# A chunked RWKV-7 recurrence in front of an expert stage: its 64x64 products woven in pairs between projection blocks

**Trace summary.** The page is one execution under the profiler, slowest core; times in us unless marked ns, Lnnn a source line. Parts: engine busy times, 40 slices in busy tenths (PEclk is TensorE's granted clock), DMA queues, the critical chain, the costliest instruction groups (busy, mean ns, idle before and its releaser), DMA issues.

```text
span 1350.6 us, 22390 instructions
## 1 busy us (share of the span) xinstructions
PE 1256.0 (93%) x9961; PEld 667.8 (49%) x9961; DVE 327.5 (24%) x557; ACT 215.2 (16%) x341; POOL 61.4 (5%) x34
## 2 busy tenths in 40 slices
PE   6999999999999999999899899989989989989996
PEld 5888888899954333433333333333333333333332
DVE  1114484145534111211111111111211111211112
ACT  4121131143212100100001110000110000110001
POOL 0000000065311000000000000000000000000000
PEclk9999999999998999999999999999999999999999
DMA  9333353211196999999999999999999999999993
GB/s 304 130 125 125 129 183 125 78 57 26 32 413 255 430 428 436 428 432 431 427 430 434 433 428 432 427 431 430 434 431 433 428 428 429 437 427 432 432 429 143
DMA packets 43007, 449.74 MB, mean 333 GB/s; under 512 B 5264, under 2 KB 6544, under 8 KB 26480
## 3 DMA queue, kind: packets, MB, share of 16 engines
q1 hardware_dynamic: 39680, 445.58, 78.7%
q10 hardware_dynamic: 3280, 3.43, 0.9%
HBM read 447.95 MB, written 1.05 MB: 332 GB/s over the span
## 4 chain that ended last, share of the span: by engine, by line
PE 66%; DMA 30%; DVE 2%; ACT 1%; issue 1%; ACTq 0%; SPq 0%; DVEq 0%
DMA ring<-in_exp_w 30%; PE ps L701 20%; PE ps L407 17%; PE ps L736 10%; PE ps L474 5%; PE ps L667 3%; PE ps L658 2%; PE ps L590 2%; PE ps L476 1%; PE ps L490 1%; PE ps L714 1%; PE ps L691 1%; DVE work L1307 1%; PE ps L723 1%; PE ps L439 1%
## 5 line engine op out<-in xcount | busy, mean ns | idle before, releaser
L701 PE MATMUL ps<-ring,work 128*64 128x512 f32 x2048 | 471.4, 616 | 48.3 <-DMA ring<-in_exp_w 48.3
L701 PEld LDWEIGHTS ps<-ring,work 128*64 128x64 f32 x2048 | 150.9, 141 | 351.6 <-issue 276.2
L407 PE MATMUL ps<-work,ring 128*128 128x256 f32 (+1 forms) x1120 | 235.0, 380 | 0.6 <-ACT work L767 0.6
L736 PE MATMUL ps<-ring,work 128*64 128x512 f32 x1024 | 225.1, 592 | 0.0
L407 PEld LDWEIGHTS ps<-work,ring 128*128 128x128 f32 (+1 forms) x1120 | 201.6, 185 | 33.7 <-issue 5.0
L1296 DVE TENSOR_SCALAR work<-ps 128x512 f32<-128x512 f32 x32 | 22.1, 692 | 500.5 <-PE ps L701 500.5
L935 ACT ACTIVATE work<-work 128x512 f32<-128x512 f32 x32 | 20.1, 630 | 734.7 <-DVE work L1296 734.7
L736 PEld LDWEIGHTS ps<-ring,work 128*64 128x64 f32 x1024 | 72.4, 136 | 129.6 <-issue 129.6
L1312 DVE COPY work<-ps 128x512 f32<-128x512 f32 x32 | 22.1, 692 | 208.2 <-PE ps L736 208.2
L667 PE MATMUL ps<-work 64*128 64x512 f32 x264 | 65.6, 615 | 0.8 <-DVE work L1312 0.8
L658 PEld LDWEIGHTS ps<-sel,work 128*128 128x128 bf16 x1536 | 53.7, 118 | 24.3 <-issue 24.3
(11 more groups left out here) (228 smaller groups left out, 785.1 us busy)
## 6 DMA issues: line engine op xcount, KB each, us to landing
ring<-in_exp_w SPq DMA_DIRECT2D x64, 4096.0 KB, 29.2
ring<-in_exp_w SPq DMA_DIRECT2D x64, 2048.0 KB, 30.1
ring<-in_w_in SPq DMA_DIRECT2D x16, 2048.0 KB, 7.7
ring<-in_w_out SPq DMA_DIRECT2D x2, 2048.0 KB, 8.6
ring<-in_w_in SPq DMA_DIRECT2D x1, 1152.0 KB, 8.6
work<-in_x SPq DMA_DIRECT2D x2, 512.0 KB, 4.1
work<-in_x ACTq DMA_DIRECT2D x2, 512.0 KB, 4.1
out<-work SPq DMA_DIRECT2D x2, 512.0 KB, 2.7
```

Source lines behind the costliest of these rows:

```text
L407: last = mm(ps[b % 4][width * g:width * g + width, 0:T], chunk(n)[:, k, c0:c0 + width], XN[:, k, :], start=k == 0, stop=k == KT - 1)
L701: last = mm(ps[4 + part][64 * half:64 * half + 64, :], xe[:, k * CAP:(k + 1) * CAP], ring[:, slot(u, k), part * D + half * 512:part * D + ...
L736: last = mm(ps[7][64 * half:64 * half + 64, :], lhs, ring[:, slot(u, 8 + j), i * D + half * 512:i * D + half * 512 + 512], start=False, st ...
```

**Timings so far.**

| what | value |
|---|---|
| time, median of 3 runs | 1351.99 us (1351.64 to 1354.59) |
| profiled execution | 1352.39 us, span 1350.6 us |
| PE busy | 1256.0 us, 93% |
| DVE, ACT, POOL busy | 327.5, 215.2, 61.4 us |
| mean DMA rate | 333 GB/s; 427 to 437 GB/s in most slices of the expert stage |
| chain by line | expert weights 30%, L701 20%, L407 17%, L736 10%, L474 5% |

**Reference program.**

```python
xn = rmsnorm(x, norm_mix_g)
p = xn @ w_in                       # 1024 x 8480: conv gb, gc, xin | r, k, v, lora 288 | gate_conv, gate_rwkv
y_conv = gb * conv3(gc * xin)       # short causal convolution per channel
# RWKV-7, 16 heads of 64; r, k, v, decay w, rate a from token-shifted p; kk = normalized k * k_k
for t in range(256):                # state S is 64 x 64 per head
    S = S * w[t] - (S @ kk[t]) (kk[t] * a[t])^T + v[t] k[t]^T
    y[t] = S @ r[t]
y_rwkv = (groupnorm(y) * ln_g + ln_b + bonus(r, k, r_k) * v) * g
h = x + (sigmoid(gate_conv) * y_conv + sigmoid(gate_rwkv) * y_rwkv) @ w_out
hn = rmsnorm(h)                     # then top 4 of 32 experts: clamped SwiGLU, 1024 -> 2048 -> 1024
out = rmsnorm(h + moe(hn))
```

**Modification.** The order of the blocks is K, R, V, gate of the RWKV branch, and then the convolution's four parts interleaved per pair of feature tiles, so that each later feature tile is finished by VectorE as it comes. The first 19 blocks use four PSUM banks, the later ones two; the six other banks serve the recurrence, which begins after block 30 and runs in short lists between the blocks. A list issues its units interleaved: the second unit of a pair takes its operands so that it uses the row and column halves that the first doesn't (`swap`). Chunks 0, 1 and 2 go through their first part together, chunk 3 follows. Turning is now a product with an identity and goes as a whole unit. The mean of the group norm is taken out by turning V with a centring matrix in place of an identity, and the running state is added by a product with an identity (`s_keep`). The bias splits of the experts move to the front. The last units of chunk 3 stand behind the last block.

```diff
-        for c0 in (COL_K, COL_R, COL_V, COL_GC, COL_XIN, COL_GB, COL_GATE_CONV, COL_GATE_RWKV):
-            stream += [(w_in, c0, CHUNK), (w_in, c0 + CHUNK, CHUNK)]
+        for c0 in (COL_K, COL_R, COL_V, COL_GATE_RWKV):
+            stream += [((c0, CHUNK),), ((c0 + CHUNK, CHUNK),)]
+        for m in range(0, KT, 2):
+            for pair in ((COL_GC, COL_XIN), (COL_GB, COL_GATE_CONV)):
+                stream += [tuple((c0 + m * P, 2 * P) for c0 in pair)]
...
-        LOADS = [n % 3 for n in range(NIN)] + [0, 1]
+        LOADS = [0, 1, 2, 0, 1, 2, 0] + [1, 0] * 6
...
+        N_SHIFT, N_FIRST = 27, 19
...
+        def bank_of(b):
+
+            return ps[b % 4 if b < N_FIRST else b % 2]
...
-            def product(bank, lhs, rhs, opens=None, closes=None):
+            def go(*units):
 
                 for m in range(KT):
                     for q in range(2):
...
+                        for bank, a, b_, swap, opens, closes, done in units:
+                            o = ps[bank][rows(q ^ swap), cols(m)]
+                            if opens is None:
+                                last = mm(o, a(q, m), b_(q, m), start=True, stop=True)
+                            else:
+                                last = mm(o, a(q, m), b_(q, m), start=opens and m == 0, stop=closes, skip_group_check=True)
+                            if m == KT - 1 and q == 1:
+                                last.then_inc(done, 1)
...
+            project(30)
+            go(upper(0))
+            go(lower(0))
+            project(31)
+            go(f_rb(0), upper(1))
+            go(lower(1))
+            project(32)
...
+            project(33)
+            go(f_rk(0), series(0, 0))
+            go(series(1, 0), f_rb(2))
+            go(square(2), f_rk(1))
+            go(turn_v(0), series(0, 1))
+            go(f_ak(2))
+            go(series(2, 0), turn_v(1))
...
+            project(56)
+            project(57)
...
+            project(66)
+            go(turn_y(2))
+            go(u_product(3))
+            go(y_state(3))
+            go(y_u(3))
...
             pe.wait_ge(merged, 2)
             out_product(0, 0, 0, 8).then_inc(wout_done, 1)
-            turn_y(2)
-            out_product(0, 1, 0)
-            turn_y(3)
-            out_product(0, 1, 4).then_inc(wout_done, 1)
+            go(turn_y(3))
+            out_product(0, 1, 0, 8).then_inc(wout_done, 1)
...
-            link(nc.vector.reciprocal(flat(i_TMP), flat(i_TMP)))
+            for i in range(2):
+                nc.vector.reciprocal(flat(i_TMP)[:, 512 * i:512 * i + 512], flat(i_TMP)[:, 512 * i:512 * i + 512])
+            shift(18)
+            for i in range(2, 4):
+                last = nc.vector.reciprocal(flat(i_TMP)[:, 512 * i:512 * i + 512], flat(i_TMP)[:, 512 * i:512 * i + 512])
```

More of the change, by code:

```diff
@@ L164, in build @@
         act_step = sem("act_step")
[L165 to L168, removed]
+        pe_e = [sem(f"pe_e{i}") for i in range(NCH)]
+        pe_f = [sem(f"pe_f{i}") for i in range(NCH)]
+        dve_e = [sem(f"dve_e{i}") for i in range(NCH)]
+        dve_f = [sem(f"dve_f{i}") for i in range(NCH)]
+        act_e = [sem(f"act_e{i}") for i in range(NCH)]
+        act_f = [sem(f"act_f{i}") for i in range(NCH)]
+        e1_made = [sem(f"e1_made{i}") for i in range(NCH)]
+        z_opened = sem("z_opened")
+        y_opened = sem("y_opened")
+        y_carried = sem("y_carried")
+        s_opened = sem("s_opened")
+        s_kept = sem("s_kept")
         z_done = sem("z_done")
@@ L229, in chunk_in @@
         def chunk_in(n):
-            return slot_in[2 * LOADS[n]], 16 * LOADS[0:n + 1].count(LOADS[n])
+            parts = [len(stream[i]) if i < NIN else 1 for i in range(n + 1) if LOADS[i] == LOADS[n]]
+            return slot_in[2 * LOADS[n]], 16 * sum(parts)
         def buffer_before(n):
@@ L238, in build, with block_of, copies @@
         blocks = [(0, 0, P), (0, P, P), (0, 2 * P, 32)]
-        for n in range(1, NIN):
+        kinds = [("shifted", b) for b in range(27)]
+        for n in range(1, 9):
             blocks += [(n, i * P, P) for i in range(CHUNK // P)]
-        N_SHIFT = 27
+        kinds += [("gate_rwkv", m) for m in range(KT)]
+        for n in range(9, NIN):
+            m0 = (n - 9) // 2 * 2
+            for m in range(2):
+                for half in range(2):
+                    blocks += [(n, 2 * P * half + m * P, P)]
+                    kinds += [((("gc", "xin"), ("gb", "gate_conv"))[n % 2 == 0][half], m0 + m)]
+        N_SHIFT, N_FIRST = 27, 19
+        u_mix, scr = flat(i_G2)[:, 1536:1792], flat(i_G2)[:, 1792:2048]
+        def bank_of(b):
+            return ps[b % 4 if b < N_FIRST else b % 2]
+        def block_of(kind, m):
+            return kinds.index((kind, m))
+        def copies(kind, m):
+            return {"gate_rwkv": m, "gc": KT + 4 * (m // 2) + m % 2, "gate_conv": KT + 4 * (m // 2) + 2 + m % 2}[kind] + 1
         def blocks_until(n):
             return max(i for i, blk in enumerate(blocks) if blk[0] == n) + 1
-        NPE, ND, NA = 21, 15, 13
+        BANK_A, BANK_B = (2, 4, 6, 2), (3, 5, 7, 3)
+        Z, U, S_, Y_, TURN_Y = 4, 5, 6, 7, (2, 3, 2, 3)
+        MERGE_AT = ((0, 0, 0), (1, 1, 1), (0, 1, 0), (0, 1, 0))
         def flat_ring(i):
@@ L321, in _ @@
             sp.dma_start(par[:], params).then_inc(const_in, 16)
-            for n, (w, c0, width) in enumerate(stream):
+            for n in range(NIN + 2):
                 if n >= 3:
@@ L336, in _ @@
                                      tails[:, :, g, :]).then_inc(lora_in, 16)
+                if n == 2:
+                    for s in range(3):
+                        sp.dma_start(b1f[E * s:E * s + E, :], exp_b1[0]).then_inc(b1_in, 16)
+                    for s in range(3):
+                        sp.dma_start(b2f[E * s:E * s + E, :], exp_b2[0]).then_inc(b2_in, 16)
             def load_expert(e, it, u):
@@ L440, in head_sums, with bonus_sums @@
                 last.then_inc(pe_sum, 1)
[L442 to L454, removed]
+            for b in range(N_FIRST):
+                project(b)
+                if 3 <= b < 11:
+                    decay_and_iclr(b - 3)
+                if b == 12:
+                    pe.wait_ge(lora_copied, 2 * KT)
                     pe.wait_ge(dve_step, 1)
                     head_sums(flat(i_TMP), (4, 5, 6, 7))
-                if i == N_SHIFT + 23:
-                    pe.wait_ge(dve_step, 4)
-                    head_sums(flat(i_BON), (4, 5, 6, 7))
+                if b in (15, 16):
+                    gate_lora(4 * (b - 15))
+            def bonus_sums():
+                pe.wait_ge(lora_copied, 3 * KT)
+                pe.wait_ge(dve_step, 5)
+                head_sums(flat(i_BON), (4, 5, 6, 7))
             rows = lambda q: slice(HEAD * q, HEAD * q + HEAD)
@@ L479, in turn @@
[L479 to L491, removed]
@@ L493, in _ @@
-            heads = lambda t, c: (lambda q, m: t[rows(q), m, toks(c)])
-            mat = lambda t: (lambda q, m: t[rows(q), cols(m)])
-            state = lambda c: (lambda q, m: st[rows(q), c % 2, m, :])
[L497 to L517, removed]
-                    pe.wait_ge(dve_step, 6)
[L519 to L530, removed]
-                        turn_apart((B[p], X[p]), heads(src, c)).then_inc(pe_l[p], 1)
-                for lv in range(3):
-                    for p, c in enumerate(chunks):
-                        pe.wait_ge(dve_l[p], n_d + 9 + 2 * lv)
-                        if lv == 0:
-                            pe.wait_ge(act_l[p], n_a + 7)
-                        turn_apart((A[p], X[p]), mat(mE[c])).then_inc(pe_l[p], 1)
-                        product(B[p], mat(mL[p]), mat(mE[c])).then_inc(pe_l[p], 1)
-                    for p, c in enumerate(chunks):
-                        pe.wait_ge(act_l[p], n_a + 9 + 2 * lv)
-                        pe.wait_ge(dve_l[p], n_d + 10 + 2 * lv)
-                        product(A[p], mat(mPT[p]), mat(mP[p])).then_inc(pe_l[p], 1)
@@ new lines, in whole, with lane_free @@
+            def whole(bank, a, b_, swap, done):
+                return bank, a, b_, swap, None, None, done
+            heads = lambda t, c, swap=0: (lambda q, m: t[rows(q ^ swap), m, toks(c)])
+            mat = lambda t, swap=0: (lambda q, m: t[rows(q ^ swap), cols(m)])
+            state = lambda c: (lambda q, m: st[rows(q), c % 2, m, :])
+            const = lambda name, swap=0: (lambda q, m: C(name, 64)[rows(q ^ swap)])
+            def lane_free(c):
+                if c == 0:
+                    pe.wait_ge(dve_step, 4)
+                elif c < 3:
+                    pe.wait_ge(hs_copied, 2 * c)
+                else:
+                    pe.wait_ge(dve_e[0], 11)
@@ new lines, in upper, with lower, factor @@
+            def upper(c):
+                lane_free(c)
+                return whole(BANK_A[c], heads(AA, c), heads(KK, c), 0, pe_e[c])
+            def lower(c):
+                lane_free(c)
```

(339 more changed lines are left out.)

556 lines of the change are left out of this document (326 added, 230 removed).

**Effect.** New time over old: 0.9954, so close to no change.

The changed kernel takes 1346.82 us (1346.58 to 1347.86, 6 runs) beside 1352.91 us (1351.64 to 1354.59, 6 runs) of the kernel before: ratio 0.9954, 95% interval 0.9942 to 0.9966. That is 6.1 us less, where 22 us were forecast. The profiled execution has a span of 1344.7 us.

A forecast was written before the change was run, and what follows sets the result against it. TensorE was taken to bound the whole part changed: 105.5 us of recurrence less 67 for pairs and lone units, 10.5 for excursions and 6 for VectorE stalls saves 22 us, giving 1330 us, range 1315 to 1368.

The forecast's parts named there:

- Four quadrants run at once: Recurrence: a unit uses two quadrants of four; if four run as well, a pair takes about 1.0 us.
- The rival: Recurrence: weight loads set the rate, a pair takes 2.0 us, 51 us come back, about 1381 us; slower given 0.28.
- 51 pairs at about 1.0 us each: Recurrence: units moved into 51 pairs and 16 lone units, a pair at about 1.0 us, the recurrence 67 us.
- 6 us of waits for VectorE: Projection blocks left with two banks: VectorE's long operations, such as a 6.5 us reciprocal in halves, stall TensorE some 6 us.
- An excursion from blocks to a list and back: Recurrence lists between projection blocks: each excursion costs about 0.4 us, 27 of them 10.5 us.
- The expert stage did shift by what the front gave up: Expert stage: should start earlier by as much as the front part gives up.
- One reading: Recurrence of the kernel before: 105.5 us holding 116 units, each taking 0.93 to 1.08 us.
- pairs and lone units: Recurrence: 51 pairs and 16 lone units, 67 us in place of 105.5 us.

**Why the prediction was wrong in size.**

The forecast was 22 us saved; 6.1 us were.

**Four quadrants run at once.** The prediction said that a pair of 64x64 units, each on two of the four quadrants (64 rows by 64 columns) of TensorE's array, takes as long as one unit. It does: two pairs take 2.02 to 2.04 us in the changed kernel, 0.51 us a unit, where a unit took 0.93 us before. With the units of each pair issued one behind the other, and nothing else changed, the kernel took 1372.2 us instead of 1346.8. The rival, that weight loads would set a pair's time at 2.0 us, fell with it. Pairing is the main cause of the gain: without it the rest of the change would have cost some 20 us (1372.2 us beside 1352.4 us of the kernel before in the same series), with it 6.1 us are saved.

**The step that failed: "51 pairs at about 1.0 us each", wherever they stand.** That price holds only for short lists between projection blocks. In the long run, 12 pairs and a lone unit between blocks 33 and 34, TensorE stood idle 9.7 of 23.5 us, in the middle of units, with 126 to 128 matmul instructions from one gap to the next. Six 16 KB packets of instructions arrived there. The run went at 0.94 us a unit, the rate of the kernel before, and with the pairs taken apart it still took 23.48 us. The gaps stayed behind the same matmul instructions of the run (the 278th, 404th, 531st, 658th and 785th) when the pairs were taken apart and when VectorE's work ahead of the recurrence was put in another order: they are tied to the program's instructions, not to another engine. Sixteen independent extra pairs in one row showed the limit bare: 128 matmuls each 3.74 us, 1375.4 us for the kernel, against 1367.4 us with the same pairs between blocks. So instructions reached TensorE more slowly than four quadrants used them, and this run gave back what pairing earns; the block behind it, at a granted clock of 0.68, took 5.33 us instead of 3.65. Together that is 11.4 us that had no term in the sum.

By the Trainium skill, "Advanced Engine Details and Errata", section ISA Cache, instructions are held in cache lines of 16 KB, 256 instructions each; it says "Only 2 cache lines!", beside a size of 128 KB for TensorE. The packets of 16 KB and the bursts of 128 matmuls with 128 weight loads agree with the line's size, and the 199 matmuls with their loads, 398 instructions, that the extra row ran before its first gap agree with two lines and not with 128 KB. The 3.74 us between lines is this case's measurement.

**The term that was too small: 6 us of waits for VectorE,** put down for the blocks being left with two banks. Ahead of the recurrence the changed kernel lost 13.9 us. Its part up to the end of block 30 took 140.2 us (18.02 to 158.24); the same work in the kernel before, 136.7 us for 35 blocks less four of 3.45 us plus one head sum of 3.43 us, comes to 126.3 us. Of the loss, 7.6 us were TensorE waiting for banks that VectorE released late, because two reciprocals of 3.3 us stood in front of each of two releases, and with two banks a block waits for the release of the one two before it; 3.9 us were blocks at the lower clock beside and behind those waits (5.41 us for one, 19.22 us for five that take 17.25); the remaining 2.4 us hold two waits for ScalarE of 0.9 and 0.8 us, the rest is not itemized. With the four reciprocals placed one by one between releases, same work, the kernel took 1341.07 us.

**What was about right.** An excursion from blocks to a list and back was priced at 0.4 us and came to 0.34: from 158.24 to 329.28 us there are 171.0 us, less 26 blocks (89.8), 51 pairs and 11 lone units (61 us, at 0.99 us a pair, by 199 instructions in 3.07 us in the extra row, and 0.93 us a unit), 9.7 idle and 1.7 for the clock leaves 8.9 us for 26 excursions. The expert stage did shift by what the front gave up: the first output product began 4.05 us earlier (368.49 instead of 372.54), the first expert 4.5 us, the end 5.9 us in the two profiled executions. Of the 1.4 us in between, 1.0 us is the first expert's first matmul, 14.78 us at a granted clock of 0.94 instead of 15.76 us at 0.88.

One reading was too coarse, without harm to the sum: of the 116 units of the kernel before, said to take 0.93 to 1.08 us each, the 24 that turn by transposing took 0.57 us. As whole products they have 32 instructions in place of 16. From the chain of the kernel before:

```profile
301.89 0.57 PE ps L490 x16
```

**The sum again, with measured terms.** The recurrence took 105.5 us before (267.07 to 372.54). Against that stand 65.5 us for pairs and lone units (67 forecast), 8.9 for excursions (10.5), 11.4 for instructions and the clock behind them (none), 13.9 ahead of the recurrence (6) and 1.6 for a later first block (none): 101.3 us, 4.2 saved in the front where 22 were forecast. The 11.4 us and the 7.9 us by which the waits were too small come to 19.3 us and the later first block to 1.6; pairs and excursions, 3.1 us cheaper than forecast, give part of it back, which leaves the 17.8 us of difference.

The first block starts at 18.02 instead of 16.45 us, because three loads for the router and the norm ahead of the experts were moved: ScalarE now issues them ahead of the square root that the norm of the input waits for, where the kernel before issued them at 267 us. They take 0.45, 0.67 and 0.50 us, one behind the other from 8.94 us on, and the table load behind them starts at 10.64 us instead of 8.95.

**What stays open.** Two blocks put into the long run did not help: 1350.5 us. They let some 250 matmuls pass without a gap, but the end of the first one released a 2 MB weight load into the run, and a gap of 3.79 us followed while an instruction packet came 6 us after the last. Whether the weights delayed it was not tested by itself, nor why that kernel's median lies some 3 us higher when its profiled execution shows no such loss behind 40 us. Single runs scatter by as much: nine of 13 runs of the kernel before took 1351.5 to 1353.0 us and four 1354.3 to 1355.5 us. Why instructions come no faster than one packet each 3.74 us is open too; the runs show the rate, not its cause.

**What to carry to other kernels.**

Price a dense stream of small matmuls twice: by columns and by instructions. Here 128 matmuls with their loads had to come in every 3.74 us, so four-quadrant pairs (1.0 us for 64 matmuls) paid in full only two at a time with 3.65 us blocks of 16 long matmuls between them (four at a time already stopped for 0.95 us); in a row they ran no faster than two quadrants. Idle time labelled "issue" in the middle of a unit, at even distances in instructions and at places that stay put when the waits change, is the sign. And when blocks go from four banks to two, every long VectorE operation ahead of a bank's release has to be cut or moved first: the same 13 us of reciprocals cost 5.8 us less when split between releases.

**What was not expected of the hardware.**

- TensorE's instructions came as 16 KB packets; in a run without other traffic one per 3.74 us fed 128 matmuls and their weight loads. A row of independent pairs ran 199 matmuls before its first gap.
- 64x64 float32 matmuls in four quadrants followed each other every 15.8 ns (128 in 2.02 us), weight loads included, against 29 ns in two (192 in 5.60 us, in the kernel before).
- A granted clock of 0.68 to 0.69 followed or lay beside idle stretches of TensorE of a few microseconds: 5.41 us for a block right after a wait of 3.35 us, 5.33 us behind the long run of gaps, which take 3.45 to 3.65 us at the full clock. Behind a wait of only 2.7 us five blocks still took 19.22 us in one kernel and 17.53 us in another with the same wait.
